# Query and key units of the second attention as high-low pairs in two shared banks, with a new unit order and the weighted values ahead of the sums

## The chip, the cores and the metric

One core of one Trainium2 chip runs the whole program. The metric is the device time of one execution in microseconds (us); lower is better. It is a float32 model forward pass whose matrix products are each split into three products of reduced-width numbers (see below).

## The reference, cut to what matters

Two transformer blocks of two layers each are computed on 256 tokens of width 1024. The change touches the second block's attention only, which has 16 heads of 64:

```python
q = jnp.matmul(h, w_q[j]).reshape(B, S, N_HEADS, HEAD_DIM).transpose(0, 2, 1, 3)
o = stick_breaking_attention(q, k, v)      # k, v = rms_norm(x, kv_norm_g) @ w_kv
m = jnp.matmul(o.transpose(0, 2, 1, 3).reshape(B, S, HD), w_o[j])
...
    # for each block of 128 queries, over the keys up to its end:
    z = jnp.einsum('bhqd,bhkd->bhqk', q_blk, k_blk,
                   preferred_element_type=jnp.float32) * inv_sqrt_d
    mask = s_idx < t_idx
    log1m = jnp.where(mask, -jax.nn.softplus(z), 0.0)
    excl = lax.cumsum(log1m, axis=3, reverse=True) - log1m
    a = jnp.where(mask, jnp.exp(jax.nn.log_sigmoid(z) + excl), 0.0)
    outs.append(jnp.einsum('bhqk,bhkd->bhqd', a, v_blk.astype(jnp.float32)))
```

## The kernel before, in words

**Units.** All weights pass through the core in 175 units of 128 x 2048 numbers, in a fixed order. SyncE loads a unit into one of three `raw` buffers; ScalarE (ACT) rounds it to its high part `w_hi` (`split_hi`, L318, four buffers); VectorE (DVE) subtracts to get the low part `w_lo` (`split_lo`, L339, three buffers); TensorE (PE) multiplies. Activations are kept as high and low parts too, side by side in one tile (`a_hl` for the query input, `b_hl` for the key and value input). Each product is high x high + high x low + low x high. Every engine executes its own instruction list in order and waits on counters (semaphores).

**Two ways to do a unit of features.** `feat_part` (which calls `three`, L663 to L665) does three matmuls of 256 columns for each of 16 weight tiles, 48 in all, and sums all three products in one half bank; DVE then copies the bank out (`feat_copy`, L1894). `pair_part` (L805, L807), used in the first block's attention, does one matmul of 512 columns (high and low activations side by side) and one of 256 for each tile, 32 in all, into two banks; DVE then adds the two halves (`halves_sum`, a tensor_reduce, L1889). `token_part` does the value units (V), also by 48 matmuls of 256 columns.

**The second attention.** Twelve units in the order `STICK_UNITS` make queries (q), keys (k) and values (v) for four groups of four heads. The first three (q0, q1, k0) are done in `stick_first` and are not changed. For the others, c = 3 to 11, PE runs the first half of a unit, then, where `STICK_MID` names one, a *step* of the attention, then the second half; in the last unit, v3, the step comes after 12 of its 48 matmuls, and step 7 comes behind it. Step t works on head pair t and is a pipeline over three steps (`stick_step`):

- `stick_z(t)`: scores, in 64-row tiles (L1188, L1190). They need the queries and keys of the group.
- `stick_cum(t-1)`: running sums of the softplus values by a triangular matrix, first of the high part `sp_hi`, then of the low part `sp_lo` (L1201, L1203, L1205). 
- `stick_av(t-2)`: weights times values, in 64-column tiles (L1216, L1218). It waits for the weights (`w_ready`, from ACT) and for `so_lo`: the output bank must have been emptied of the output before, and the last reader of that is DVE's *low copy* (`stick_low_part`, L2213).

**DVE's list in one unit with a step** is: `stick_weights` (mask the scores L2186; subtract the sums, L2194, when `stick_cum` is done), `split_lo` of the unit after next, the copy of this unit's queries or keys out of its bank (it waits for the unit's last matmul), and `stick_rest` (softplus L2201, high part L2205, low part L2207, low copy L2213). ACT has abs, exp, ln of step t (L1661 to L1666), then the weights' exp (L1671), a high copy, `split_hi` and, for a v unit, the copy of the values.

Of the kernel before, what the change touches and what calls it, by code (L numbers as in the profile page):

```python
# [25 lines left out]
T = 256  # L26
D = 1024
DT = D // P
# [55 lines left out]
for _name, _n in (("first_g", DT), ("sub_g", 1), ("conv_b", 2 * 2 * FT), ("conv_w", 2 * 3 * 2 * FT),  # L84
# [2 lines left out]
    _at += _n  # L87
NCOL = _at

STICK_UNITS = (("q", 0), ("q", 1), ("k", 0), ("v", 0), ("k", 1), ("v", 1), ("q", 2), ("k", 2), ("v", 2), ("q", 3),  # L90
               ("k", 3), ("v", 3))
STICK_MID = {3: 0, 4: 1, 5: 2, 6: 3, 8: 4, 9: 5, 11: 6}
STICK_END = {11: 7}
LN_DONE = 11

# [24 lines left out]
def build(nc, xT, x_rows, gains, cols, rows, ws, wsT, rel_bias, onehot, line_dram, lines_dram, out):  # L120
    ctx = ExitStack()
    with ctx:
        def sb(name, shape, dt=F32):
            return ctx.enter_context(nc.sbuf_tensor(name, shape, dt))

        def sem(name):
            return ctx.enter_context(nc.semaphore(name))
# [5 lines left out]
        x = sb("x", [P, 2, D])  # L133
        a_hl = sb("a_hl", [P, DT, 2, T], F32R)
        a_hi, a_lo = a_hl[:, :, 0, :], a_hl[:, :, 1, :]
        b_hl = sb("b_hl", [P, DT, 2, T], F32R)
        b_hi, b_lo = b_hl[:, :, 0, :], b_hl[:, :, 1, :]
# [34 lines left out]
        def view(at, *shape):  # L172
            n = math.prod(shape)
            assert at + n <= REGION
            v = region[:, at:at + n]
            if len(shape) == 2:
                return v.rearrange("p (a b) -> p a b", a=shape[0])
            if len(shape) == 3:
                return v.rearrange("p (a b c) -> p a b c", a=shape[0], b=shape[1])
            return v  # L180
# [14 lines left out]
        qT = view(0, DT, T)  # L195
        kT = view(2048, DT, T)
# [38 lines left out]
        wk = ctx.enter_context(nc.psum_tensor("wk", [P, NB, 2 * T], F32))  # L235
# [51 lines left out]
        sq_ready, sk_ready, sv_ready = sem("sq_ready"), sem("sk_ready"), sem("sv_ready")  # L287
# [204 lines left out]
        def two(ap):  # L492
            return ap.rearrange("p (e t) -> p e t", e=2)
# [166 lines left out]
        def _(pe):  # L660
            def three(o, still, still_lo, moving, moving_lo, first, last):

                pe.matmul(o, still, moving, start=first, stop=False, skip_group_check=True)  # L663
                pe.matmul(o, still, moving_lo, start=False, stop=False, skip_group_check=True)  # L664
                return pe.matmul(o, still_lo, moving, start=False, stop=last, skip_group_check=True)  # L665
# [116 lines left out]
            def feat_part(u, bank, ks, hi=a_hi, lo=a_lo):  # L782

                if ks[0] == 0:
                    pe.wait_ge(lo_ready, u + 1)
                wh = w_hi[:, u % HIGH, :].rearrange("p (k m) -> p k m", k=DT)
                wl = w_lo[:, u % LOW, :].rearrange("p (k m) -> p k m", k=DT)
                for k in ks:
                    for m in range(2):
                        c = slice(m * P, (m + 1) * P)  # L790
                        mm = three(wk[:, bank, m * T:(m + 1) * T], wh[:, k, c], wl[:, k, c],
                                   hi[:, k, :], lo[:, k, :], k == 0 and m == 0, k == DT - 1)
                if ks[-1] == DT - 1:
                    mm.then_inc(unit_done, 1)

            def pair_part(u, banks, ks):

                if ks[0] == 0:
                    pe.wait_ge(lo_ready, u + 1)
                wh = w_hi[:, u % HIGH, :].rearrange("p (k m) -> p k m", k=DT)  # L800
                wl = w_lo[:, u % LOW, :].rearrange("p (k m) -> p k m", k=DT)
                for k in ks:
                    for m in range(2):
                        c = slice(m * P, (m + 1) * P)
                        pe.matmul(banks[:, m, :], wh[:, k, c], a_hl[:, k, :, :].rearrange("p e t -> p (e t)"),  # L805
                                  start=k == 0, stop=False, skip_group_check=True)
                        mm = pe.matmul(banks[:, m, T:2 * T], wl[:, k, c], a_hi[:, k, :],  # L807
                                       start=False, stop=k == DT - 1, skip_group_check=True)
                if ks[-1] == DT - 1:
                    mm.then_inc(unit_done, 1)  # L810
# [278 lines left out]
            for j in range(1, 4):  # L1089
                u = U_DIFF + 3 * j  # L1090
# [29 lines left out]
            u = U_DIFF + 12  # L1120
# [15 lines left out]
            wh = w_hi[:, U_POOL % HIGH, :].rearrange("p (g k m) -> p g k m", g=4, k=2)  # L1136
            wl = w_lo[:, U_POOL % LOW, :].rearrange("p (g k m) -> p g k m", g=4, k=2)
# [44 lines left out]
            def stick_z(t):  # L1182

                if t:
                    pe.wait_ge(z_masked, 2 * t)
                for e in range(2):
                    r = slice(HD * e, HD * e + HD)
                    pe.matmul(acc[:, e, 0:2 * P], kT[r, t, 0:P], qT[r, t, 0:2 * P],  # L1188
                              start=True, stop=True, skip_group_check=True)
                    mm = pe.matmul(acc[:, e, 2 * P:3 * P], kT[r, t, P:2 * P], qT[r, t, P:2 * P],  # L1190
                                   start=True, stop=True, skip_group_check=True)
                mm.then_inc(z_done, 1)
# [29 lines left out]
            def stick_step(t):  # L1222

                if t < DT:
                    stick_z(t)
                if 1 <= t <= DT:
                    stick_cum(t - 1)
                if t >= 2:
                    stick_av(t - 2)

            def stick_first(base):
# [17 lines left out]
            def stick_unit(c, half):  # L1249


                u = U_STICK + c
                ks = range(0, DT // 2) if half == 0 else range(DT // 2, DT)
                kind, j = STICK_UNITS[c]
                if kind == "q":
                    if half == 0:
                        pe.wait_ge(sq_ready, j)
                    feat_part(u, 0, ks)
                elif kind == "k":
                    if half == 0:  # L1260
                        pe.wait_ge(sk_ready, j)
                    feat_part(u, 1, ks, b_hi, b_lo)
                else:
                    if half == 0:
                        pe.wait_ge(sv_ready, 2 * j)
                    if c < 11:
                        token_part(u, 2, half, range(DT), b_hi, b_lo)
                    elif half == 0:
                        token_part(u, 2, 0, ks, b_hi, b_lo)
                    else:  # L1270
                        token_part(u, 2, 0, ks, b_hi, b_lo)
                        token_part(u, 2, 1, range(DT), b_hi, b_lo)

            def stick_there(t):

                if t % 2 == 0 and t < DT:
                    pe.wait_ge(sq_ready, t // 2 + 1)
                    pe.wait_ge(sk_ready, t // 2 + 1)
                if t >= 2:
                    pe.wait_ge(sv_ready, 2 * ((t - 2) // 2 + 1))  # L1280
# [3 lines left out]
            for c in range(3, 12):  # L1284
                if c == 3:
                    pe.wait_ge(sq_ready, 2)
                stick_unit(c, 0)
                if c in STICK_MID:
                    stick_there(STICK_MID[c])
                    stick_step(STICK_MID[c])  # L1290
                stick_unit(c, 1)
# [7 lines left out]
            u = U_STICK + 12  # L1299
# [19 lines left out]
        def _(act):  # L1319
# [364 lines left out]
            for c in range(3, 12):  # L1684
                kind, j = STICK_UNITS[c]
                if c in STICK_MID:
                    stick_step(STICK_MID[c])
                split_hi(act, U_STICK + c + CUT)
# [15 lines left out]
        def _(dve):  # L1704
# [182 lines left out]
            def halves_sum(u, banks, dst, done):  # L1887
                dve.wait_ge(unit_done, u + 1)
                dve.tensor_reduce(dst, banks.rearrange("p m (e t) -> p m t e", e=2), AX.X, ALU.add).then_inc(done, 1)  # L1889

            def feat_copy(u, bank, dst, done):

                dve.wait_ge(unit_done, u + 1)
                dve.tensor_copy(dst, two(wk[:, bank, :])).then_inc(done, 1)  # L1894
# [219 lines left out]
            for j in range(1, 4):  # L2114
                u = U_DIFF + 3 * j
# [108 lines left out]
            for c in range(3, 12):  # L2224
                kind, j = STICK_UNITS[c]
                u = U_STICK + c
                if c == 3:
                    split_lo(dve, U_STICK + 4)
                if c in STICK_MID:
                    stick_weights(STICK_MID[c])  # L2230
                split_lo(dve, u - 1 + CUT)
                if kind == "q":
                    feat_copy(u, 0, qT[:, 2 * j:2 * j + 2, :], sq_ready)
                elif kind == "k":
                    feat_copy(u, 1, kT[:, 2 * j:2 * j + 2, :], sk_ready)
                if c in STICK_MID:
                    stick_rest(STICK_MID[c])
            stick_weights(7)
# [108 lines left out]
```

## Time and profile before

| | |
|---|---|
| median of 3 runs | 1061.95 us (1061.67 to 1061.98) |
| the profiled execution | 1062.77 us, of which the span between first and last instruction is 1060.9 us |
| PE busy | 1049.4 us, 99% of the span |
| DVE, ACT, POOL busy | 777.5, 614.7, 120.8 us |
| chain that ended last | PE 88%, DVE 7%, ACT 2% |
| the second attention's units and steps | from about 763 to 876 us of the span |

PE's granted clock was 0.999 of full in the mean. In the changed kernel the line numbers are higher by 1 on PE and by 5 to 10 on DVE.

A row of a timeline gives start, duration, engine, line, operation, output<-input, shapes and, in brackets, the idle time before it. The duration of a matmul is longer than the distance to the next one, since matmuls overlap; what a matmul costs is the distance between starts.

### The profile page before, as it was taken

The page shows a single profiled execution, that of the slowest core. Times are in us where ns is not written, and L with a number is a line of the kernel's source. Part 1 is how long each engine was busy: PE and PEld are TensorE (multiplying, and loading weights), DVE is VectorE, ACT ScalarE, POOL GpSimd, SP SyncE. Part 2 cuts the span into 40 slices and gives each one's busy share as a digit, 9 for nine tenths or more (in the row PEclk, how much of TensorE's full clock was granted, in tenths as well). Part 3 has the DMA queues.
Part 4 walks back from the last instruction along what each step waited for, and adds up shares of the span by engine and source line. Part 5 has one row for each costly group of instructions (what it writes and reads, how often), then busy time and mean ns, then how long its engine had stood idle before and what let it go on. Part 6 is the DMA issues. An engine that isn't in the chain of part 4 may idle for free.

```text
span 1060.9 us, 15317 instructions
## 1 busy us (share of the span) xinstructions
PE 1049.4 (99%) x6174; PEld 921.2 (87%) x6174; DVE 777.5 (73%) x932; ACT 614.7 (58%) x840; POOL 120.8 (11%) x115
## 2 busy tenths in 40 slices
PE   9999999999999999999999999999999999999997
PEld 7989888888989898888888988888899979888886
DVE  6878877667887789767778956556687868655654
ACT  7757666557666677665657535344575656534432
POOL 0000432220000004662110000000000000000000
PEclk9999999999999999999999999999999999999999
DMA  8944885564554446576451674555274435665551
GB/s 314 350 145 162 289 302 184 179 209 145 181 175 161 159 155 229 190 253 216 169 199 40 236 293 166 202 195 177 101 246 152 133 107 192 225 203 194 177 180 40
DMA packets 31574, 202.20 MB, mean 191 GB/s; under 512 B 3688, under 2 KB 3856, under 8 KB 9104
## 3 DMA queue, kind: packets, MB, share of 16 engines
q1 hardware_dynamic: 28464, 189.16, 50.8%
q0 software_dynamic: 3040, 12.07, 3.4%
q8 instruction: 49, 0.80, 0.3%
q14 instruction: 21, 0.17, 0.0%
HBM read 200.15 MB, written 2.63 MB: 191 GB/s over the span
## 4 chain that ended last, share of the span: by engine, by line
PE 88%; DVE 7%; ACT 2%; DMA 1%; issue 1%; SPq 0%; POOL 0%; DVEq 0%; ACTq 0%; POOLq 0%
PE wk L687 22%; PE wk L733 13%; PE acc L663 9%; PE acc L664 9%; PE acc L665 9%; PE wk L663 5%; PE wk L664 4%; PE wk L665 4%; PE wk L714 3%; DVE w_lo L339 2%; PE acc L714 1%; DMA raw<-ws 1%; PE wk L805 1%; PE acc L901 1%; DVE x L1753 1%
## 5 line engine op out<-in xcount | busy, mean ns | idle before, releaser
L339 DVE TENSOR_TENSOR w_lo<-raw,w_hi 128x2048 fp32r<-128x2048 f32 x161 | 369.1, 2298 | 48.5 <-ACT w_hi L318 43.5
L318 ACT ACTIVATE w_hi<-raw 128x2048 fp32r<-128x2048 f32 x166 | 316.5, 1910 | 17.5 <-DMA raw<-ws 13.0
L687 PE MATMUL wk<-a_hl,w_hi 128*128 128x512 f32 x1024 | 243.7, 390 | 0.2
L687 PEld LDWEIGHTS wk<-a_hl,w_hi 128*128 128x128 f32 x1024 | 190.5, 188 | 39.4 <-DVE region L1986 0.6
L663 PE MATMUL acc<-w_hi,b_hl 128*128 128x512 f32 x432 | 168.9, 391 | 0.0
L664 PE MATMUL acc<-w_lo,b_hl 128*128 128x512 f32 x432 | 168.6, 390 | 0.0
L665 PE MATMUL acc<-w_hi,b_hl 128*128 128x512 f32 x432 | 168.1, 389 | 0.0
L733 PEld LDWEIGHTS wk<-a_hl,w_lo 128*128 128x128 f32 x1216 | 155.0, 191 | 5.1
L733 PE MATMUL wk<-a_hl,w_lo 128*128 128x256 f32 (+1 forms) x1216 | 157.8, 283 | 0.0
L1637 ACT ACTIVATE region<-wk 128x512 f32<-128x512 f32 x30 | 18.0, 599 | 154.9 <-PE wk L733 154.9
L665 PEld LDWEIGHTS acc<-w_hi,b_hl 128*128 128x128 f32 x432 | 81.1, 188 | 17.2
L663 PEld LDWEIGHTS acc<-w_hi,b_hl 128*128 128x128 f32 x432 | 81.3, 188 | 15.7
L664 PEld LDWEIGHTS acc<-w_lo,b_hl 128*128 128x128 f32 x432 | 81.3, 188 | 15.2
L1996 DVE SCALAR_TENSOR_TENSOR region<-region,prm 128x256 f32<-128x256 f32 x176 | 82.9, 512 | 11.9 <-ACT region L1518 10.3
L2155 DVE TENSOR_TENSOR region<-wk,region 128x512 f32<-128x512 f32 x30 | 20.7, 690 | 89.8 <-ACT region L1637 89.8
L378 POOL TENSOR_TENSOR region<-region 128x512 f32<-128x512 f32 x20 | 53.2, 2660 | 236.2 <-ACT region L1542 236.2
L1506 ACT ACTIVATE region<-wk 128x512 f32<-128x512 f32 x42 | 25.0, 594 | 67.8 <-PE wk L733 67.8
L1518 ACT ACTIVATE region<-region,prm 128x256 f32<-128x256 f32 x88 | 47.9, 593 | 14.9 <-DVE region L1986 14.9
L1986 DVE TENSOR_TENSOR region<-wk,region 128x512 f32<-128x512 f32 x42 | 28.9, 687 | 33.2 <-ACT region L1506 33.1
L558 POOL DMA_DIRECT2D gain<-gains x13 | 7.5, 576 | 374.1 <-DVE b_hl L2166 189.2
L714 PE MATMUL wk<-a_hl,w_hi 128*128 128x256 f32 x384 | 49.4, 284 | 0.4 <-DVE a_hl L1803 0.4
L714 PEld LDWEIGHTS wk<-a_hl,w_hi 128*128 128x128 f32 x384 | 47.5, 191 | 1.1 <-issue 0.6
(274 smaller groups left out, 1564.3 us busy)
## 6 DMA issues: line engine op xcount, KB each, us to landing
raw<-ws SPq DMA_DIRECT2D x172, 1024.0 KB, 4.9
gain<-gains POOLq DMA_DIRECT2D x13, 512.0 KB, 5.4
raw<-ws SPq DMA_DIRECT2D x12, 256.0 KB, 6.5
region<-rows SPq DMA_DIRECT2D x1, 1664.0 KB, 11.0
lines_dram<-line_dram POOLq DMA_DIRECT2D x1, 1536.0 KB, 7.8
bias<-gains POOLq DMA_DIRECT2D x3, 512.0 KB, 5.8
region<-xT SPq DMA_DIRECT2D x4, 256.0 KB, 6.2
x<-x_rows SPq DMA_DIRECT2D x1, 1024.0 KB, 8.5
```

The source lines that it names most:

```text
L318: act.activation(w_hi[:, u % HIGH, :], raw[:, u % RAW, :], ACT.Copy).then_inc(hi_ready, 1)
L339: dve.tensor_tensor(low_of(u), raw[:, u % RAW, :], w_hi[:, u % HIGH, :].bitcast(F32), ALU.subtract).then_inc(lo_ready, 1)
L378: eng.tensor_tensor(hf[:, p:p + 2, :], gl[:, p:p + 2, :], cv[:, p:p + 2, 1, :], ALU.mult)\
L663: pe.matmul(o, still, moving, start=first, stop=False, skip_group_check=True)
L664: pe.matmul(o, still, moving_lo, start=False, stop=False, skip_group_check=True)
L665: return pe.matmul(o, still_lo, moving, start=False, stop=last, skip_group_check=True)
L687: pe.matmul(banks[:, m, :], wh[:, k, m * P:(m + 1) * P], a_hl[:, k, :, :].rearrange("p e t -> p (e t)"), start=k == 0, stop=False, skip_gr ...
L714: pe.matmul(banks[:, m, :].rearrange("p (e t) -> p e t", e=2)[:, :, c], wh[:, k, m * P:(m + 1) * P], x[:, k, :, c], start=h == 0 and k == ...
L733: mm = pe.matmul(banks[:, m, T + c.start:2 * T], wl[:, k, m * P:(m + 1) * P], hi[:, k, c], start=False, stop=k == DT - 1, skip_group_check ...
L1518: act.activation(cv[:, p + a, q, :], hb[:, p + a, q, 2:HW], ACT.Identity, scale=w, bias=bb)\
L1986: dve.tensor_tensor(hb[:, p + a, :, 2:HW], ffn_banks(n, i, a)[:, :, 0:T], ffn_low[:, a, :, :], ALU.add)\
L1996: dve.scalar_tensor_tensor(out=cv[:, p + a, q, :], in0=hb[:, p + a, q, tap:tap + T], scalar=prm[:, bass.ds(col, 1)], in1=cv[:, p + a, q, : ...
```

## The change

Four units (k1, q2, k2, k3) go from `feat_part` to `pair_part`, into the banks `wk[:, 0:2]` which they share; the fourth query unit q3 (`STICK_NARROW`, c = 9) stays narrow, but in bank 2, which it shares with the value units. DVE's copy of the four becomes `halves_sum`. Waits on `sq_ready`, `sk_ready` and `sv_ready` guard the shared banks. The units' order changes from v0 k1 v1 q2 k2 v2 q3 k3 v3 to v0 k1 v1 q2 v2 k2 q3 k3 v3. Steps 0 to 3 stay with units c = 3 to 6; step 4 goes from c = 8 to 9, step 5 from c = 9 to 10, step 6 stays with c = 11. In steps 2 to 7 `stick_av(t - 2)` stands ahead of `stick_cum(t - 1)` instead of behind it.

```diff
-STICK_UNITS = (("q", 0), ("q", 1), ("k", 0), ("v", 0), ("k", 1), ("v", 1), ("q", 2), ("k", 2), ("v", 2), ("q", 3),
+STICK_UNITS = (("q", 0), ("q", 1), ("k", 0), ("v", 0), ("k", 1), ("v", 1), ("q", 2), ("v", 2), ("k", 2), ("q", 3),
                ("k", 3), ("v", 3))
-STICK_MID = {3: 0, 4: 1, 5: 2, 6: 3, 8: 4, 9: 5, 11: 6}
+STICK_NARROW = 9
+STICK_MID = {3: 0, 4: 1, 5: 2, 6: 3, 9: 4, 10: 5, 11: 6}
...
-            def pair_part(u, banks, ks):
+            def pair_part(u, banks, ks, x=a_hl):
...
-                        pe.matmul(banks[:, m, :], wh[:, k, c], a_hl[:, k, :, :].rearrange("p e t -> p (e t)"),
+                        pe.matmul(banks[:, m, :], wh[:, k, c], x[:, k, :, :].rearrange("p e t -> p (e t)"),
                                   start=k == 0, stop=False, skip_group_check=True)
-                        mm = pe.matmul(banks[:, m, T:2 * T], wl[:, k, c], a_hi[:, k, :],
+                        mm = pe.matmul(banks[:, m, T:2 * T], wl[:, k, c], x[:, k, 0, :],
...
                 if t < DT:
                     stick_z(t)
+                if 2 <= t < DT:
+                    stick_av(t - 2)
                 if 1 <= t <= DT:
                     stick_cum(t - 1)
-                if t >= 2:
+                if t >= DT:
                     stick_av(t - 2)
...
-                if kind == "q":
+                if c == STICK_NARROW:
                     if half == 0:
-                        pe.wait_ge(sq_ready, j)
-                    feat_part(u, 0, ks)
+                        pe.wait_ge(sv_ready, 6)
+                    feat_part(u, 2, ks)
+                elif kind == "q":
+                    if half == 0:
+                        pe.wait_ge(sk_ready, 2)
+                    pair_part(u, wk[:, 0:2, :], ks)
                 elif kind == "k":
                     if half == 0:
+                        pe.wait_ge(sq_ready, j + 1 if j < 3 else 3)
                         pe.wait_ge(sk_ready, j)
-                    feat_part(u, 1, ks, b_hi, b_lo)
+                    pair_part(u, wk[:, 0:2, :], ks, b_hl)
                 else:
                     if half == 0:
                         pe.wait_ge(sv_ready, 2 * j)
+                        if j == 3:
+                            pe.wait_ge(sq_ready, 4)
...
-                if kind == "q":
-                    feat_copy(u, 0, qT[:, 2 * j:2 * j + 2, :], sq_ready)
+                if c == STICK_NARROW:
+                    feat_copy(u, 2, qT[:, 2 * j:2 * j + 2, :], sq_ready)
+                elif kind == "q":
+                    halves_sum(u, wk[:, 0:2, :], qT[:, 2 * j:2 * j + 2, :], sq_ready)
                 elif kind == "k":
-                    feat_copy(u, 1, kT[:, 2 * j:2 * j + 2, :], sk_ready)
+                    halves_sum(u, wk[:, 0:2, :], kT[:, 2 * j:2 * j + 2, :], sk_ready)
```

PE's list in step 2, in the middle of unit v1, from the second of two score pairs on: before, the scores (acc<-region) are followed by the sums (tri, ones) and then the weighted values (wk<-region).

```order
L1188 MATMUL acc<-region 128x256
L1190 MATMUL acc<-region 128x128
L1201 MATMUL acc<-sp_hi,tri 128x512
L1203 MATMUL acc<-sp_hi,tri 128x256
L1205 MATMUL acc<-sp_hi,ones 128x256
L1201 MATMUL acc<-sp_lo,tri 128x512
L1203 MATMUL acc<-sp_lo,tri 128x256
L1205 MATMUL acc<-sp_lo,ones 128x256
L1216 MATMUL wk<-region 64x256
L1218 MATMUL wk<-region 64x128
L1216 MATMUL wk<-region 64x256
L1218 MATMUL wk<-region 64x128
```

In the changed kernel the weighted values stand right behind the scores, and the sums lead into the unit's second half.

```order
L1189 MATMUL acc<-region 128x256
L1191 MATMUL acc<-region 128x128
L1217 MATMUL wk<-region 64x256
L1219 MATMUL wk<-region 64x128
L1217 MATMUL wk<-region 64x256
L1219 MATMUL wk<-region 64x128
L1202 MATMUL acc<-sp_hi,tri 128x512
L1204 MATMUL acc<-sp_hi,tri 128x256
L1206 MATMUL acc<-sp_hi,ones 128x256
L1202 MATMUL acc<-sp_lo,tri 128x512
L1204 MATMUL acc<-sp_lo,tri 128x256
L1206 MATMUL acc<-sp_lo,ones 128x256
```

The four matmuls of the weighted values moved over the six of the sums; nothing else in the step did.

DVE's list in the changed kernel from step 5 (in unit k3) to step 7: every low copy (o_lo_t) stands behind the sums' subtraction, a weight split and, in k3, the reduce.

```order
L2196 SCALAR_TENSOR_TENSOR region<-acc,tmask 128x3x128 x2
L2204 TENSOR_TENSOR region<-region,acc 128x768
L340 TENSOR_TENSOR w_lo<-raw,w_hi 128x2048
L1899 TENSOR_REDUCE region<-wk 128x512
L2211 SCALAR_TENSOR_TENSOR region<-region 128x768
L2215 CAST sp_hi<-region 128x768
L2217 TENSOR_TENSOR sp_lo<-region,sp_hi 128x768
L2223 TENSOR_TENSOR o_lo_t<-wk,o_hi_t 128x256
L2196 SCALAR_TENSOR_TENSOR region<-acc,tmask 128x3x128 x2
L2204 TENSOR_TENSOR region<-region,acc 128x768
L340 TENSOR_TENSOR w_lo<-raw,w_hi 128x2048
```

The same stretch before, from step 5 (then in unit q3) to step 6 (in v3): unit k3 has no step of its own, and its copy stands with one more weight split between the two steps.

```order
L2186 SCALAR_TENSOR_TENSOR region<-acc,tmask 128x3x128 x2
L2194 TENSOR_TENSOR region<-region,acc 128x768
L339 TENSOR_TENSOR w_lo<-raw,w_hi 128x2048
L1894 COPY region<-wk 128x512
L2201 SCALAR_TENSOR_TENSOR region<-region 128x768
L2205 CAST sp_hi<-region 128x768
L2207 TENSOR_TENSOR sp_lo<-region,sp_hi 128x768
L2213 TENSOR_TENSOR o_lo_t<-wk,o_hi_t 128x256
L339 TENSOR_TENSOR w_lo<-raw,w_hi 128x2048
L1894 COPY region<-wk 128x512
L2186 SCALAR_TENSOR_TENSOR region<-acc,tmask 128x3x128 x2
```

The unit without a step, k3, has gone from between steps 5 and 6; steps 4, 5, 6 and 7 now follow one another at one unit's distance or less.

## Rows read from the trace of the kernel before

**Rows 1.** The page, busy time of each engine; PE's granted clock in 40 slices

```profile
PE 1049.4 (99%) x6174; PEld 921.2 (87%) x6174; DVE 777.5 (73%) x932; ACT 614.7 (58%) x840; POOL 120.8 (11%) x115
...
PEclk9999999999999999999999999999999999999999
```

**Rows 2.** Waits of PE over the whole span, longest first (total, times, longest)

```profile
PE acc L663 <- DVE a_hl L1803: 1.3, 1, 1.3
```

**Rows 3.** Timeline of PE, steps 1 and 2 and the units around them

```profile
790.09 0.28 PE L1205 MATMUL acc<-sp_lo,ones 128*128 128x256 f32 x1
790.21 0.28 PE L663 MATMUL wk<-b_hl,w_hi 128*128 128x256 f32 x1
...
793.09 0.28 PE L663 MATMUL wk<-w_hi,b_hl 128*128 128x256 f32 x1
...
795.85 0.28 PE L665 MATMUL wk<-w_hi,b_hl 128*128 128x256 f32 x1
796.05 0.71 PE L1188 MATMUL acc<-region 64*128 64x256 f32 x4
...
796.91 0.50 PE L1201 MATMUL acc<-sp_hi,tri 128*128 128x512 f32 x1
...
797.48 0.39 PE L1201 MATMUL acc<-sp_lo,tri 128*128 128x512 f32 x1
...
797.83 0.28 PE L1205 MATMUL acc<-sp_lo,ones 128*128 128x256 f32 x1
798.04 0.66 PE L1216 MATMUL wk<-region 128*64 128x256 f32 x4
...
798.85 0.38 PE L663 MATMUL wk<-w_hi,b_hl 128*128 128x256 f32 x1
```

**Rows 4.** Timeline of PE, a pair unit of the first attention (16 pairs, then transposes)

```profile
330.72 0.40 PE L805 MATMUL wk<-a_hl,w_hi 128*128 128x512 f32 x1
...
336.37 0.82 PE L1033 MATMUL acc<-ident,region 128*128 128x128 f32 x6
```

**Rows 5.** Chain that ended last, an up unit of the last MLP (start, us)

```profile
1027.85 3.63 PE wk L687 x16
1031.47 1.91 PE wk L733 x16
```

**Rows 6.** Timelines of PE (last sum of step 4) and DVE (up to the low copy)

```profile
821.07 0.28 PE L1205 MATMUL acc<-sp_lo,ones 128*128 128x256 f32 x1
...
821.39 0.95 DVE L2194 TENSOR_TENSOR region<-region,acc 128x768 f32<-128x768 f32 x1
822.26 2.29 DVE L339 TENSOR_TENSOR w_lo<-raw,w_hi 128x2048 fp32r<-128x2048 f32 x1
...
826.92 0.42 DVE L2213 TENSOR_TENSOR o_lo_t<-wk,o_hi_t 128x256 fp32r<-128x256 f32 x1
```

**Rows 7.** DVE: the copy in its place (timeline), the reduce (its line: ns min/median/max)

```profile
834.00 0.69 DVE L1894 COPY region<-wk 128x512 f32<-128x512 f32 x1 [0.72 <-PE wk L665]
834.61 0.95 DVE L2201 SCALAR_TENSOR_TENSOR region<-region 128x768 f32<-128x768 f32 x1
...
L1889 DVE TENSOR_REDUCE region<-wk x6: 1215/1218/1222, 298.7 to 345.2; 128x512 f32<-128x1024 f32 x6
```

**Rows 8.** Timelines of DVE and PE, a matmul that had to wait for DVE

```profile
357.96 2.29 DVE L339 TENSOR_TENSOR w_lo<-raw,w_hi 128x2048 fp32r<-128x2048 f32 x1 [1.12 <-ACT w_hi L318]
...
360.30 0.50 PE L663 MATMUL wk<-w_hi,b_hl 128*128 128x512 f32 x1 [0.18 <-DVE w_lo L339]
```

**Rows 9.** Timelines of PE and DVE, step 7's sums and what step 8 needs

```profile
850.17 0.28 PE L1205 MATMUL acc<-sp_lo,ones 128*128 128x256 f32 x1
...
855.14 0.96 DVE L2207 TENSOR_TENSOR sp_lo<-region,sp_hi 128x768 fp32r<-128x768 f32 x1
...
856.78 0.39 PE L1201 MATMUL acc<-sp_hi,tri 128*128 128x512 f32 x1
```

## The prediction

> **What bounds the kernel now.** I read the page first: PE is busy 99% of the span at full granted clock in every slice [rows 1]. Then the waits of PE over the whole span: the longest is 1.3 us and none lies in the second attention [rows 2]. So in the stretch that the change touches PE runs without a pause, and the time there is the sum of distances between PE's starts. A saving on PE shortens the kernel by as much; a slower DVE or ACT costs nothing until PE has to wait. The change therefore has two sides, and I worked out both: what PE's own list gets shorter by, and whether PE still finds everything ready. For the second side I read the timelines of PE and DVE side by side, step by step.
>
> **Saving 1: pair units.** A narrow unit is 48 matmuls of 256 columns; 24 of them take 2.88 us from start to start (790.21 to 793.09 [rows 3]), 0.12 each, so 5.76 for a unit. A pair unit in the first attention, with the same alternation of one 512 and one 256, took 5.65 us (330.72 to 336.37 [rows 4]), 0.353 for a pair. That is 0.11 us less, and 0.44 for four units. The nearest other row is an up unit that does its sixteen 512s first and then its sixteen 256s, 3.63 + 1.91 = 5.54 [rows 5]: by it 0.88. I take 0.44, since the changed code alternates; 0 and 0.88 are the bounds.
> The Trainium skill (TensorE: Matmul & The Clock Gate, Back-to-back issue gap) gives N/2.4 + 2.5 ns between isolated matmuls at full clock: 109 and 216 ns, so 5.24 for a narrow unit and 5.20 for a pair unit, a saving of only 0.04 a unit and 0.16 for four. The trace has 120 ns, not 109, and the measured pair unit decides.
>
> **Saving 2: one switch of tiling less in a step.** PE's steps show that going over from one kind of tile to another costs about 0.1 us: narrow unit to scores 0.20 instead of 0.12 (795.85 to 796.05), scores to sums 0.11 (the first sum matmul lasts 0.50, the like one behind it 0.39), sums to weighted values 0.21 instead of 0.12 (797.83 to 798.04), weighted values to the unit 0.10 (a duration of 0.38, not 0.28). Sums to a unit costs nothing: 790.09 to 790.21 [rows 3]. Before, a step had four such places. Now it is unit, scores, weighted values, sums, unit: three places cost and the last is free. So 0.10 a step, 0.60 for steps 2 to 7. Scores straight to weighted values is in no row; bounded by 0 and 0.2, with 0.10 as at its neighbours.
> The Trainium skill (TensorEngine Tiling (Array Packing), Key Properties) says that changing the tiling mode drains the engine. By that rule scores to weighted values, 64-row tiles to 64-column tiles, is a full switch, which gives the same 0.10; the trace agrees with the rule at its four places.
>
> **Cost: the low copy comes too late for PE.** The weighted values of a step wait for the low copy of the previous one, made by DVE as the last thing in its list for that step. Two distances have to be compared.
> DVE: from the end of the sums' last matmul (821.07 + 0.28 = 821.35) to the end of the low copy (826.92 + 0.42 = 827.34) it takes 5.99 us in step 4, with subtraction, a weight split of 2.29, softplus, two roundings and the copy behind one another [rows 6]. PE starts about 0.05 after DVE's end (357.96 + 2.29 = 360.25, start 360.30 [rows 8]), so 6.04. Where the unit has a plain copy in between, 0.61 more (834.00 to 834.61), 6.65. Where it has the reduce, which lasts 1.22 and not 0.69, 0.53 more again: 7.18 [rows 7].
> PE: behind the sums comes half a unit, half the next one, and the scores. Counted from the same end (the next start lies 0.16 before it: pitch 0.12, duration 0.28), a scores part is 0.94 (0.08 of switch, 796.05 to 796.91 [rows 3]).
> Before, sums and weighted values in the old order gave PE one more weighted-values part (about 1.0) and one more sums part (about 1.0) in between, and a whole unit between steps 5 and 6; that was the cover. Now:
> - step 3: half of v1 2.88, half of q2 2.82, 0.94, less 0.16 = 6.48 against 6.04: no wait, 0.44 to spare.
> - step 4: three more units lie in between: no wait.
> - step 5: half of q3 2.88, half of k3 2.82: 6.48 against 6.65 (q3's copy): waits 0.17.
> - step 6: half of k3 2.82, only 12 matmuls of v3 1.44, 0.94, less 0.16 = 5.04 against 7.18 (k3's reduce): waits 2.14. About 0.3 of it falls ahead of the scores, which need k3's reduce itself: 0.91 + 2.20 + 1.22 + 0.05 = 4.38 against 4.10.
> - step 7: the other 36 matmuls of v3 4.32, 0.94, less 0.16 = 5.10 against 6.04: waits 0.94.
> - step 8: DVE has sp_lo 5.93 us after step 7's sums (850.17 + 0.28 to 855.14 + 0.96 = 856.10, 5.65, and 0.05: 5.70) and PE wants it after two groups of output matmuls and the first half of its sums; PE's 850.45 to 856.78 was 6.33 with the weighted values in between [rows 9]; less these 0.9 it is 5.4, and 0.47 more (797.48 less 796.91, less the 0.10 of a switch) makes 5.9 for the low part: just no wait.
> Together 3.25 us. Behind the waiting matmuls stand the sums and the second half of the unit, so all of PE moves back. ACT does not become late: its exp of the weights needs DVE's subtraction, which stands ahead of the weight split and the reduce in DVE's list. The weight splits are each for the unit after next and keep units of slack, so the loads on SP's queue move back with PE and cost nothing. The steps' shift from c = 8, 9 to 9, 10 is what takes the idle unit away from between steps 5 and 6; its own price is in the 2.14.
>
> **Sum.** -0.44 - 0.60 + 3.25 = +2.21 us. The profiled execution's span of 1060.9 would become 1063.1. That execution took 1062.77, 0.82 above the median of the runs; the change in the median should be the same: 1061.95 + 2.2 = 1064.2 us. A measurement here tells a change from none at about 0.2%, 2.1 us, so the forecast lies right at that line.
>
> **Rivals.**
> - *PE's side cheaper (0.38).* The same waits, but scores to weighted values costs no switch, or the switch passes while PE waits anyway, or pair units run at 5.54. Against a DVE that sets the pace from step 4 on, a faster PE only waits longer, so of these savings (6 x 0.1 and 4 x 0.11) about half is kept: 0.5 at most for each. +1.2 to +2.1: 1063.2 to 1064.0, within 0.2%.
> - *No wait at all (0.08, the other side).* PE finds every low copy ready and only the savings are left: -1.04, 1060.9. It decides if DVE's 7.18 at step 6 were under 5.04, which needs the weight split of 2.2 us out of its way; DVE's list has it ahead of the reduce and the low copy. For it: the trace of before has no PE wait here. Even pair units at 5.54 (0.44 more) and a free switch (0.6) with it would give -2.1; only these ends are faster by over 0.2% (0.03).
> - *DVE's side dearer (0.09).* Step 8 waits too and each DVE chain is 0.2 longer, since the reduce reads banks next to those PE writes: five places, +1, 1065.2 to 1066. The six reduces of the first attention all lasted 1.22, under the same neighbours [rows 7], against it.
> - *PE's clock falls in the wait (0.05).* The longest wait of before, 1.3 us, left the granted clock at full [rows 1, 2]; 2.14 is longer than any in the trace. At half the granted level the 4.32 us left of v3 would take 8.64: +4.3 on top, 1068.5.
> The Trainium skill (TensorE: Matmul & The Clock Gate, What's actually happening) says that an idle PE goes back to 1.2 GHz; the rows above agree only as far as 1.3 us, and no row here has such a fall.
>
> **How the numbers follow.** The forecast, +2.1 to +3.2, has 0.40: each of its waits is a difference of two sums of measured rows, and together they are 3.25 only if each sum is right to 0.1. Its own range is 1064.1 to 1065.2. The range of 1062.7 to 1065.6 takes in the first rival with some room below and the lower part of the third, and leaves out no wait at all, the clock, and the rest of the third. Faster by over 0.2%: 0.03. Within: 0.38 + 0.05 = 0.43. Slower by over 0.2%: 0.40 + 0.09 + 0.05 = 0.54.
>
> **What the changed profile would show.** PE has 64 matmuls fewer, 6110 for 6174, and four units at about 5.65 without their steps. PE's waits name the low copy ahead of the weighted values in steps 5, 6 and 7, about 0.2, 1.9 and 0.9 us, and the reduce ahead of the scores of step 6, 0.3. The first sum matmul after the weighted values lasts 0.50, and the unit behind the sums starts 0.12 after them. The forecast is wrong if step 6 shows no wait (then DVE did not hold the low copy back), if the waits are there but the granted clock dips, or if the weighted values start late behind the scores without a named wait (then the switch is dearer than 0.1).

## The result, and the profile after

The changed kernel took 1064.41 us (median of 10 executions) and the kernel before 1062.11 beside it: ratio 1.0025, 95% interval 1.0017 to 1.0032, 2.3 us slower. On another chip the changed kernel, run once more, took 1064.39 us beside 1062.45: ratio 1.0019 (1.0010 to 1.0028). The forecast was 1064.2, range 1062.7 to 1065.6.

The page of the changed kernel, busy times and the granted clock in 40 slices, to be held against [rows 1]:

```profile
PE 1049.8 (99%) x6110; PEld 919.4 (86%) x6110; DVE 778.7 (73%) x932; ACT 613.8 (58%) x840; POOL 120.7 (11%) x115
...
PEclk9999999999999999999999999999999999999999
```

The 64 matmuls are gone, and at this coarseness nothing else shows. The waits of PE over the span (total, times, longest) do. Those of L1217 and L1189 are new and lie in the second attention; the line between them is that of [rows 2]:

```profile
PE wk L1217 <- DVE o_lo_t L2223: 2.7, 3, 1.9
PE acc L664 <- DVE a_hl L1813: 1.3, 1, 1.3
...
PE acc L1189 <- issue: 0.2, 1, 0.2
```

L1217 is the first group of the weighted values, L2223 the low copy; L1189 is the scores, and "issue" means that the profile names no engine for that wait (by the times it is k3's reduce, as forecast: it ends at 839.55 and the scores start at 839.64). Why the copy is late stands in the timeline of DVE between the sums of step 5 and the copy that step 6 needs, and the pause in PE's:

```profile
835.25 0.96 DVE L2204 TENSOR_TENSOR region<-region,acc 128x768 f32<-128x768 f32 x1 [1.12 <-PE acc L1206]
836.12 2.28 DVE L340 TENSOR_TENSOR w_lo<-raw,w_hi 128x2048 fp32r<-128x2048 f32 x1
838.33 1.22 DVE L1899 TENSOR_REDUCE region<-wk 128x512 f32<-128x1024 f32 x1
839.46 0.95 DVE L2211 SCALAR_TENSOR_TENSOR region<-region 128x768 f32<-128x768 f32 x1
840.44 0.56 DVE L2215 CAST sp_hi<-region 128x768 fp32r<-128x768 f32 x1
841.04 0.96 DVE L2217 TENSOR_TENSOR sp_lo<-region,sp_hi 128x768 fp32r<-128x768 f32 x1
841.91 0.42 DVE L2223 TENSOR_TENSOR o_lo_t<-wk,o_hi_t 128x256 fp32r<-128x256 f32 x1
```

```profile
839.64 0.71 PE L1189 MATMUL acc<-region 64*128 64x256 f32 x4 [0.17 <-issue]
840.15 0.42 PE L1191 MATMUL acc<-region 64*128 64x128 f32 x4
842.47 0.80 PE L1217 MATMUL wk<-region 128*64 128x256 f32 x4 [1.90 <-DVE o_lo_t L2223]
```

From the sums of step 5 DVE works without a gap: 835.25 to 842.33 is 7.08 us; the 7.18 of the forecast ran from the end of those sums to PE's start. PE has only half a unit, twelve matmuls and the scores to do meanwhile, and stands still for 1.90 us.

There is one more thing, which the 40 slices hide. Windows of 1 us behind the pause (columns: length of the window, the busy shares of PE, PEld, DVE, ACT and POOL, then the granted clock, the DMA share and GB/s):

```profile
842.00:843.00 1.00, 0.53 (x5) 0.44 (x7) 1.00 (x3) 0.00 (x0) 0.00 (x0) 0.93 0.57 238
843.00:844.00 1.00, 1.00 (x7) 0.67 (x4) 0.26 (x1) 0.71 (x1) 0.00 (x0) 0.50 0.00 0
844.00:845.00 1.00, 1.00 (x4) 0.89 (x4) 0.00 (x0) 0.97 (x2) 0.00 (x0) 0.50 0.00 0
845.00:846.00 1.00, 1.00 (x6) 0.92 (x5) 0.26 (x1) 0.85 (x2) 0.00 (x0) 0.50 0.00 0
846.00:847.00 1.00, 1.00 (x9) 1.00 (x9) 1.00 (x2) 0.27 (x1) 0.00 (x0) 0.86 0.00 0
```

The granted clock is at half, its 1.2 GHz level, from about 842.9 to 846.3, right behind the pause. In the repeat of the same kernel it is not. Its pauses in steps 6 and 7, and the windows behind the first:

```profile
840.26 0.42 PE L1191 MATMUL acc<-region 64*128 64x128 f32 x4
842.59 0.66 PE L1217 MATMUL wk<-region 128*64 128x256 f32 x4 [1.90 <-DVE o_lo_t L2223]
...
849.39 0.39 PE L1191 MATMUL acc<-region 64*128 64x128 f32 x4
850.74 0.66 PE L1217 MATMUL wk<-region 128*64 128x256 f32 x4 [0.95 <-DVE o_lo_t L2223]
```

```profile
842.00:843.00 1.00, 0.41 (x4) 0.41 (x6) 1.00 (x4) 0.00 (x0) 0.00 (x0) 1.00 0.63 262
843.00:844.00 1.00, 1.00 (x11) 0.74 (x8) 0.37 (x1) 0.60 (x1) 0.00 (x0) 1.00 0.00 0
```

So two executions of one program have the same pause of 1.90 us, and only in one does the clock fall.

**A ledger.** To compare versions to 0.1 us I take one stretch in each trace, from the first scores to the first transposes behind the attention. In the kernel before:

```profile
781.51 0.49 PE L1188 MATMUL acc<-region 64*128 64x256 f32 x2
...
874.78 1.03 PE L901 MATMUL acc<-ident,region 128*128 128x128 f32 x8
```

That is 93.27 us from start to start. In the repeat (full clock) it is 780.97 to 876.11, 95.14: **+1.87**. In the first profile it is 96.33: **+3.06**, so the execution with the fall of the clock is 1.19 longer here. What lies outside the stretch differs between profiles by up to 0.8 us (1060.9 less 93.27 is 967.63, 1063.3 less 96.33 is 966.97). The changed code does not run there, so it is left out of this comparison.

### The profile page after: what moved, and what is told of

It is laid out like the page before. It is cut to its first block, busy times and chain, and to the rows that moved or that the text cites. A ratio compares the mean times of both kernels' runs of the same rounds, so it can differ in the third digit from the quotient of the medians.

```text
span 1063.3 us, 15189 instructions
## 1 busy us (share of the span) xinstructions
PE 1049.8 (99%) x6110; PEld 919.4 (86%) x6110; DVE 778.7 (73%) x932; ACT 613.8 (58%) x840; POOL 120.7 (11%) x115
## 4 chain that ended last, share of the span: by engine, by line
PE 89%; DVE 7%; issue 1%; ACT 1%; POOL 0%; DVEq 0%; ACTq 0%; POOLq 0%
PE wk L688 22%; PE wk L734 13%; PE acc L664 10%; PE acc L665 10%; PE acc L666 10%; PE wk L664 4%; PE wk L665 3%; PE wk L666 3%; PE wk L715 3%; DVE w_lo L340 2%; PE wk L806 2%; PE acc L715 1%; PE wk L808 1%; PE acc L902 1%; DVE x L1763 1%
```

## The experiments

The times, each beside the kernel before on the same chip (medians, us), and the stretch of the profiled execution against the 93.27 of before:

| version | time | before | ratio (95%) | stretch |
|---|---|---|---|---|
| sums first | 1062.58 | 1062.48 | 1.0000 (0.9991 to 1.0009) | +0.66 |
| before, values first | 1062.18 | 1062.48 | 0.9995 (0.9986 to 1.0004) | -0.13 |
| narrow units | 1063.94 | 1062.48 | 1.0016 (1.0007 to 1.0024) | +1.71 |
| pause filled | 1064.43 | 1062.48 | 1.0017 (1.0008 to 1.0026) | +1.83 |
| low copy early | 1062.25 | 1062.39 | 0.9998 (0.9988 to 1.0007) | -0.39 |
| before, both | 1061.33 | 1062.39 | 0.9989 (0.9980 to 0.9998) | -1.18 |
| mixed | 1061.67 | 1062.39 | 0.9993 (0.9984 to 1.0002) | -0.71 |
| longer pause, step 7 | 1065.98 | 1062.39 | 1.0033 (1.0020 to 1.0046) | +4.34 |
| low copy early, k3 narrow | 1061.50 | 1062.45 | 0.9987 (0.9978 to 0.9996) | -0.89 |
| longer pause, step 6 | 1066.20 | 1062.45 | 1.0032 (1.0020 to 1.0045) | +4.41 |
| the same, filled | 1065.10 | 1062.45 | 1.0025 (1.0016 to 1.0035) | +2.84 |
| changed kernel again | 1064.39 | 1062.45 | 1.0019 (1.0010 to 1.0028) | +1.87 |

**Sums first.** The changed kernel, with the order of a step put back:

```diff
                     stick_z(t)
-                if 2 <= t < DT:
-                    stick_av(t - 2)
                 if 1 <= t <= DT:
                     stick_cum(t - 1)
-                if t >= DT:
+                if t >= 2:
                     stick_av(t - 2)
```

> The changed kernel with the sums ahead of the weighted values again in every step; pair units, shared banks and unit order stay. Theory (the loss is the low copy that the weighted values wait for): the order before hides it; what is left is a wait of the sums of step 6 for sp_hi and sp_lo, about 0.6 + 0.3 us, less 0.6 saved by the pair units: 0.3 us above the kernel before, +0.0 to +0.8, and no wait on the low copy. Rival (pair units with their reduce and the new unit order are the loss, whatever the order in a step): +2 us or more, as the changed kernel.

All waits on the low copy are gone. In their place PE waits, in step 6, for the two halves of the softplus that the sums read:

```profile
841.99 0.51 PE L1202 MATMUL acc<-sp_hi,tri 128*128 128x512 f32 x1 [0.48 <-DVE sp_hi L2213]
...
842.98 0.51 PE L1202 MATMUL acc<-sp_lo,tri 128*128 128x512 f32 x1 [0.25 <-DVE sp_lo L2215]
```

DVE is as late as ever; only the cheaper wait is left. The time (0.10 above) and the stretch (+0.66) both lie in the expected range. At the steps' new places and with DVE's list as it is, the order of the step is what makes the kernel slower.

**Before, values first.** The opposite edit: the kernel before with the new order of a step alone.

> The kernel before with one part of the change: the weighted values ahead of the sums in steps 2 to 7. Theory: 0.1 us saved in each of six steps; the low copy is late only in step 7 (5.1 us of PE against 6.04), 0.9 us; steps 5 and 6 have a unit without a step between them and do not wait: +0.3 us, 0.0 to +0.6. Rival (this order is the loss by itself, at each close pair of steps): +2 us. Rival (switch from scores to weighted values dearer than its neighbours): above +0.8 with no more than 0.9 of waits.

One wait of 0.97 us came, in step 7, as expected, and yet the stretch is 0.13 shorter and not 0.3 longer. Start to start that wait costs 1.04, so six steps save 1.17 us: 0.20 a step, twice the forecast's 0.10. At the old places of the steps the new order alone costs nothing in sum: the loss needs the two together.

**Narrow units.** The changed kernel with q2, k1, k2 and k3 done as before and their plain copies on DVE:

```diff
-                    pair_part(u, wk[:, 0:2, :], ks)
+                    feat_part(u, 0, ks)
...
-                    halves_sum(u, wk[:, 0:2, :], kT[:, 2 * j:2 * j + 2, :], sk_ready)
+                    feat_copy(u, 1, kT[:, 2 * j:2 * j + 2, :], sk_ready)
```

> The changed kernel with narrow units of 48 matmuls and plain copies in place of the pair units and reduces; unit order, steps and weighted values first stay. Theory (unit order with weighted values first is the loss): waits of 0.1, 1.5 and 0.9 us in steps 5, 6 and 7, no saving by pairs: +1.9 us against before. Rival (the reduce is the loss): without it the waits vanish and the time is within 0.5 us of before.

Waits of 1.55 us in step 6 and 0.96 in step 7 stay: the reduce adds only 0.35 to the pause of step 6, and the 0.17 ahead of its scores. From the first scores to those of step 5 this kernel takes 51.68 us and the changed one 51.25, with no wait in either; the 0.43 belongs to three and a half pair units, 0.12 each.

**Low copy early.** The changed kernel, with one DVE instruction, in steps 2 to 6, moved ahead of the unit's copy or reduce and of the softplus:

```diff
                 stick_soft(t)
-                stick_low_part(t)
+                if t >= 7:
+                    stick_low_part(t)
...
                 split_lo(dve, u - 1 + CUT)
+                if c in STICK_MID:
+                    stick_low_part(STICK_MID[c])
```

> The changed kernel with one instruction moved: for steps 2 to 6 VectorE makes the low copy of the values (0.33 us) right behind the low weight split, ahead of the pair unit's 1.22 us reduce and of the softplus tail (0.98, 0.59 and 0.86 us); nothing else differs. If the late low copy is the whole loss, the three waits on it (0.16, 1.90 and 0.66 us in the changed kernel's profile) are gone, what is left is some 0.6 us of the scores of step 6 behind the reduce and some 0.3 us of the sums of step 7 behind the low part of the softplus, and the time is 0.2 to 0.4 us under the kernel before: 0.44 to 0.64 for pair units plus 0.6 for switches, less these waits and 0.3 of later VectorE work. If instead the wide pair units or values ahead of sums cost by themselves, it stays 1 us or more above the kernel before.

The waits on the low copy are all gone, and the stretch goes from +1.87 to -0.39: 2.26 us come back by moving 0.42 us of work. That settles the cause of the loss. The rival of the expectation, pair units or the new order costing by themselves, would have stayed 1 us or more above. By the median (0.14 under) the gain over the kernel before is smaller than expected; the trace shows half a microsecond ahead of the scores of step 6, which need k3's reduce:

```profile
840.36 0.71 PE L1189 MATMUL acc<-region 64*128 64x256 f32 x4 [0.50 <-issue]
```

**Before, both.** The kernel before with values first and the low copy early.

> The kernel before with weighted values ahead of the sums, as in the values-first run, and the low copy early as well; its units are the narrow ones. Only the switch saving acts (6 steps of 0.10 us) and no wait is left to set against it: 0.6 us under the kernel before. If the order by itself saves nothing and the values-first run was only lucky, no difference.

No wait of PE is left in the stretch, and it is 1.18 us shorter. This is the cleanest measure of the switch (1.18 by six steps is 0.20), and the first version whose interval lies below the kernel before: 1.06 us faster by the medians.

**Mixed.** Low copy early, and `t != 5` added to the condition for values first.

> The changed kernel with the low copy early and, in step 5 alone, the sums ahead of the weighted values again, so that the scores of step 6 don't come so early that they wait for the reduce of k3 (0.17 instead of 0.6 us of wait). Low-copy theory: 0.6 to 0.8 us under the kernel before, the best of all versions, and 0.3 to 0.4 under the run with the low copy early alone. If that scores' wait is not what eats the gain, the same time as that run.

0.72 under, the stretch 0.71: the wait ahead of the scores is gone, as expected. But it is not the best of all versions, which I had expected; the one before it (kernel before, both edits) is 0.47 shorter in the stretch. A switch is worth twice what I had put in, so giving one up cost more, and steps 6 and 7 have a further wait, shown in the next run.

**Low copy early, k3 narrow.**

> The changed kernel with the low copy early, and k3 alone done narrow again with its plain copy (0.6 us) instead of the 1.22 us reduce. With all four units wide and the copy early the stretch was 0.39 us shorter than before, though switches (6 x 0.20, as the values-first runs show) and pair units (4 x 0.12) should give 1.7. If k3's reduce, for which the scores of step 6 waited (0.5 us) and behind which the softplus of the later steps stood, eats the rest, this run keeps three pair units and loses the wait: 1.0 to 1.2 us under the kernel before, like the narrow kernel with both edits (1.1 under). If it is the new order of units and steps that costs, it stays at 0.4 under.

0.95 under, the stretch 0.89. Six switches and three pair units should give 1.54. The rest shows in the weight loads ahead of the sums, which wait for the low half of the softplus in steps 6 and 7:

```profile
842.16 0.19 PEld L1202 LDWEIGHTS acc<-sp_lo,tri 128*128 128x128 f32 x1 [0.21 <-DVE sp_lo L2220]
...
849.65 0.19 PEld L1202 LDWEIGHTS acc<-sp_lo,tri 128*128 128x128 f32 x1 [0.32 <-DVE sp_lo L2220]
```

From start to start these two places take 0.28 and 0.39 longer than without a wait (step 6: 0.29 from the last matmul on the high part, 841.87, to 842.16, where 0.12 is usual, then a first matmul of 0.34, not 0.23). That is 0.67, the whole of the missing 0.65. The traces of the two versions before, low copy early and mixed, have the same two waits of 0.2 and 0.3. Low copy early is 0.39 under where six switches and four pair units should give 1.67: 0.67 of the missing 1.28 are these two waits, and some 0.6 is the wait of the scores of step 6 for k3's reduce, which this run gives back for the 0.12 of one pair unit. So with the steps at their new places DVE is still just too late with the softplus. Pair units and the full gain of the order were not had together in any version.

**The pause and the clock.** First 16 matmuls on a zero tile in the pause of step 6 of the changed kernel, none of whose results is used:

```diff
+                if t == 6:
+                    pe.wait_ge(logw_ready, 5)
+                    keep_warm(acc[:, 2, 0:T], FILL)
```

> The changed kernel with 16 matmuls of 256 zero columns into a free bank between the scores and the weighted values of step 6, in PE's longest pause; the result does not use them. Theory of the clock (in some executions TensorE's granted clock falls to half behind that pause, which adds 1 to 2 us to them): the pause is filled, no execution falls, all lie at 1063.9 to 1064.5 and the mean clock is 0.999 in each. Rival (the spread has another cause): some executions still at 1065 to 1066.5. If zero columns don't count as work for the clock, the fall stays too.

The clock stayed full in its profile, at the length of the undisturbed kernel (+1.83). But the expectation for the times missed: 1064.43 is as good as the changed kernel's own median, five of the eleven executions lie above the expected 1064.5, and the longest, 1065.20, has a mean granted clock of 1.000. One filled pause didn't show in the median, and not all of the spread is the clock. So I made the pause longer, by three more copies of 0.33 us:

```diff
                     dve.wait_ge(so_hi, t - 1)
+                    for i in range(3 if t == 6 else 0):
+                        dve.tensor_tensor(o_lo_t[:, 5 + i, :], stick_out(t - 2), o_hi_t[:, t - 2, :].bitcast(F32),
+                                          ALU.subtract)
```

> The changed kernel with the pause of TensorE in step 6 made longer: VectorE makes the low copy three times more (into rows that are written again later) before the one that is waited for, 3 x 0.33 = 1.0 us. Low-copy theory, with the granted clock as it was: TensorE's wait in step 6 grows from 1.9 to 2.9 us and the time by 1.0 us over the changed kernel, to some 1065.4. Clock theory: behind a longer pause the granted clock falls to half in every execution and not in some of them; the time is then 1.0 + 1.3 = 2.3 us over the undisturbed changed kernel, some 1066.6, and all executions lie close together.

The place was my mistake: the copy that DVE makes in its list for step 6 is the one that PE needs in step 7. The trace has 1.90 us of pause in step 6, as before, and 1.95 in step 7, and only behind the second is the clock at half (0.68, 0.50, 0.50 and 0.62 in the windows from 852 to 856). Of the 2.47 us over the undisturbed changed kernel (4.34 less 1.87), 1.0 is the pause and 1.5 the fall. The five executions took 1065.13 to 1066.89, not close together as the clock theory expected. Then with `t == 5`, without and with 22 zero matmuls in the pause:

> The changed kernel with three more low copies (1.0 us of VectorE) ahead of the one that step 6 waits for; in the run before this kind they stood one step later and made step 7's pause 1.95 us. Now step 6's pause should be 2.9 us, step 7's about 1.0. Low-copy theory: 1.0 us over the changed kernel with the granted clock full. Clock theory, if the length of the pause decides: a fall in every execution behind step 6, another 1.2 us. If the fall is decided by something else than the length of the pause, some executions have it and some don't, as in the changed kernel, and they spread over 1 us or more.

> As the run with the 2.9 us pause in step 6, but 22 matmuls of 256 columns on a zero tile (0.12 us each, 2.6 us, into a bank that the sums overwrite) run in that pause; the wait itself is left as it is. If an idle TensorE is what makes the granted clock fall, no fall behind step 6 and every execution 1.0 us over the undisturbed changed kernel (some 1065.1, close together); against the unfilled run the median is lower by the share of falls. If the fall has another cause, both runs are alike.

> The changed kernel once more, unchanged, on the same chip as these runs: 1.8 us over the kernel before where the granted clock stays full, 3.0 where it falls once; by the ten executions seen, four in ten have the fall. It is the base for the two runs with the longer pause.

The unfilled run, its pause and the windows behind it:

```profile
843.27 1.13 PE L1217 MATMUL wk<-region 128*64 128x256 f32 x4 [2.90 <-DVE o_lo_t L2226]
```

```profile
841.00:842.00 1.00, 0.00 (x0) 0.00 (x0) 1.00 (x2) 0.00 (x0) 0.00 (x0) 1.00 0.99 410
842.00:843.00 1.00, 0.00 (x0) 0.00 (x0) 1.00 (x4) 0.00 (x0) 0.00 (x0) 0.53 0.36 148
...
848.00:849.00 1.00, 1.00 (x7) 1.00 (x7) 1.00 (x1) 1.00 (x3) 0.00 (x0) 0.56 0.08 16
```

The filled run, same places:

```profile
840.52 2.58 PE L936 MATMUL acc<-warm 128*128 128x256 bf16 x22
843.48 0.66 PE L1218 MATMUL wk<-region 128*64 128x256 f32 x4 [0.39 <-DVE o_lo_t L2230]
```

```profile
841.00:842.00 1.00, 1.00 (x12) 0.90 (x10) 0.96 (x3) 0.00 (x0) 0.00 (x0) 1.00 0.93 393
842.00:843.00 1.00, 1.00 (x11) 0.73 (x8) 1.00 (x5) 0.00 (x0) 0.00 (x0) 1.00 0.47 197
```

In the pause of 2.90 us the granted clock falls to half while PE still stands idle (the window from 842 reads 0.53), and it is there for nearly 7 us; with the same delay and PE busy in most of it, it stays full. That is one trace of each. The stretches differ by 1.57 us, the medians by 1.1. In none of the five unfilled executions is the mean granted clock above 0.998. That fits a fall in each of them but doesn't prove it: the filled execution above, whose clock is full in the whole stretch, has a mean of 0.998 too, and so have 16 of the 85 executions of the kernel before that its medians in the table rest on. Nor do the filled ones lie close together as expected: two of ten, with means of 1.000 and 0.999, took 1066.06 and 1066.17. What made these longer is open.

## Why the forecast held, step by step

- **Saving 1, pair units: right.** 0.11 forecast, 0.12 measured (0.43 over three and a half units). The price of DVE's longer reduce was also as forecast: 1.22 us each.
- **Saving 2, the switch: mis-sized, 0.10 a step in the forecast, 0.20 measured.** The step that failed is "Scores straight to weighted values is in no row; bounded by 0 and 0.2, with 0.10 as at its neighbours". Step 2 of the changed kernel shows it at nothing:

```profile
795.05 0.28 PE L666 MATMUL wk<-w_hi,b_hl 128*128 128x256 f32 x1
795.26 0.71 PE L1189 MATMUL acc<-region 64*128 64x256 f32 x4
795.80 0.40 PE L1191 MATMUL acc<-region 64*128 64x128 f32 x4
796.12 0.66 PE L1217 MATMUL wk<-region 128*64 128x256 f32 x4
...
796.93 0.50 PE L1202 MATMUL acc<-sp_hi,tri 128*128 128x512 f32 x1
797.26 0.28 PE L1204 MATMUL acc<-sp_hi,tri 128*128 128x256 f32 x1
...
797.84 0.28 PE L1206 MATMUL acc<-sp_lo,ones 128*128 128x256 f32 x1
797.97 0.28 PE L664 MATMUL wk<-w_hi,b_hl 128*128 128x256 f32 x1
```

  Unit to scores is 0.21 (0.09 over the pitch); scores to weighted values takes 0.86 from start to start, what scores to sums took in [rows 3], where the extra 0.11 then came on top in the first sum matmul; weighted values to sums 0.33 instead of 0.23; sums to unit 0.13. Two switches are left of four. The rule of the Trainium skill that the forecast set beside this (TensorEngine Tiling (Array Packing), Key Properties: changing the tiling mode drains the engine) would make this place a full switch; this trace shows no cost there.
- **The waits: right in place and cause, 0.28 too small in sum.** Full-clock idle times are 0.17, 0.17 (ahead of the scores of step 6, reported as "issue"), 1.90 and 0.95, 3.19 in all against 3.25. But a wait costs more than the idle time that the trace gives it, since a matmul normally starts before the modelled end of the one ahead: in step 6 the distance 840.26 to 842.59 is 2.33 and without a wait 0.32 (795.80 to 796.12 in step 2), so 2.01 for an idle time of 1.90. Worked out so, the four are 0.24, 0.25, 2.01 and 1.03: 3.53.
- **Step 8, "just no wait": right.** No wait of 0.1 us or more is shown there.
- **The sum.** Six switches by 0.20 and four pair units by 0.12 against 3.53: -1.18 - 0.49 + 3.53 = +1.86; measured +1.87 at full clock. The forecast's +2.21 had the savings 0.63 too small and the waits 0.28 too small. The same terms give the other versions: values first -1.18 + 1.04 = -0.14 (measured -0.13), narrow units -1.18 and waits of 0.20, 1.63 and 1.04, +1.69 (measured +1.71).
- **Rival "PE's side cheaper": half of it happened.** The switch was free, the 0.6 was there, and the waits took some of it back, as it said; its 1063.2 to 1064.0 is where the changed kernel would lie at full clock (1062.11 + 1.87 = 1063.98).
- **Rival "PE's clock falls in the wait": it happened in one of the two profiled executions, at a quarter of its price.** I priced it at 4.3 us as if all of v3 ran at half clock. The clock was back after some 3 us, and the wait of step 7 shrank from 0.95 to 0.66 because PE came later: 1.19. Over both chips 21 executions of the changed kernel were timed: the eleven with a mean granted clock of 0.999 or more took 1063.91 to 1064.43 (median 1064.17), the ten at 0.998 or less 1064.39 to 1066.55 (median 1065.25). That looks like two kinds of execution, and the median of 1064.41 like a mix of them; but the mean clock is a rough sign, as said above, and only the profiled ones are known. With full clock alone the changed kernel would lie at 1063.98, inside the range as well. That my 1064.2 came nearer still is luck: two errors cancel, a net too dear by 0.35, and no clock.
- **The other two rivals** (no wait at all; DVE's side dearer) show in no trace of the unedited change. The former's condition, the low copy ahead of the reduce, is what the early-copy runs built.

Left open: why a pause of 1.90 us is followed by a fall in one execution and not in another, what besides the clock spreads the executions (the kernel before, without a pause, ranges from 1061.71 to 1063.96 on one chip), and why filling step 6's pause alone didn't lower the median; step 7's pause of 0.95 was left in that run.

## What to carry to other kernels

When a change lets one engine run ahead, list for every moved step what it reads, and where the maker of each of those stands in the other engine's list: here 2.26 us hung on 0.42 us of work that stood last in a list with no need to. What the bound engine saves ahead of a wait only makes the wait longer; moving the small piece forward and taking the order's gain gave the only versions whose interval lies below the kernel before (1061.33 against 1062.39, 1061.50 against 1062.45). And price a wait start to start, with what the clock may do behind it.

## What the runs showed of the hardware

- Going from scores (64-row tiles) to weighted values (64-column tiles) cost nothing that shows, while each passage between either of them and full 128 by 128 tiles cost 0.08 to 0.11 us.
- The granted clock fell to half in or right behind idle stretches of PE of 1.90, 1.95 and 2.90 us, but not behind others of 1.90 us (two traces) and 1.55 us in step 6. It stayed low for some 3 us twice and for nearly 7 us once, and the stretch was longer by 1.2 to 1.6 us for it. In the two traces with matmuls on zeros in the pause it did not fall. The Trainium skill (TensorE: Matmul & The Clock Gate, What's actually happening) says that idleness brings the engine back to 1.2 GHz; the traces agree in that each of these falls came in or behind an idle stretch.
